# Feed-forward products of a two-layer encoder step: order of block loads, staged rows, low parts and casts

## The chip, the cores and the metric
One core of a Trainium2 chip runs the whole step as one program. The metric is the device time of an execution in microseconds (us); the figure of a kernel is the median of its runs.

## The reference, cut to what matters
The step computes 1152 tokens (1024 prompt, 8 x 16 sample) through two layers of width 1024. The change lies in the feed-forward stage of each layer, width 2816, all in float32:

```python
def _convffn(h, buf, w_up, conv_w, w_down):
    a = jnp.einsum('bld,df->blf', h, w_up)
    a, buf_new = _causal_dwconv(a, buf, conv_w)
    gate, up = jnp.split(a, 2, axis=-1)
    return jnp.einsum('blf,fd->bld', jax.nn.silu(gate) * up, w_down), buf_new
...
    f, new_fconv = _convffn(_rmsnorm(x, lp['norm2_g']), past['fconv'],
                            lp['ffn_w_up'], lp['ffn_conv_w'], lp['ffn_w_down'])
    x = x + f
```

`_causal_dwconv` is a causal convolution of width 3 along the tokens, for each column by itself.

## The kernel before, in words
`ffn_stages` writes five instruction streams by hand, one for each engine: TensorE (PE), ScalarE (ACT), VectorE (DVE), GpSimd (POOL) and SyncE (SP), which issues the DMAs. There is no planner: each stream runs in the order in which it is written, and semaphores hold it where it must wait.

**Pairs and products.** After two plain tiles the two large multiplications go in 32 steps, called pairs here, s = 0 to 31. Pairs 0 to 19 (s < UPS = 20) are of the up projection: each makes one gate tile and one up tile of 128 columns. Pairs 20 to 31 are of the down projection, in three groups of four (HK = 4); one group takes six tiles of activated rows. A pair is a 2 x 2 block product done with seven products in place of eight (Winograd's form). The weights' side has the blocks A11, A12, A22 and the sums S1, S2, S3, S4, which POOL makes from the raw blocks (`sum_of`). The moving side has the rows B11, B21, B22 and their sums T1 to T4. The seven products come in the order A11/B11, S1/T1, S2/T2, S4/B22, S3/T3, A12/B21, A22/T4. In the down half a new set of rows begins with each group; its sums T are made in the last pair of the group before, called a border (`BORDERS` = 19, 23, 27), partly from rows staged in SBUF ahead of time (`staged_rows`, and `ffn_up` and `ffn_old` reused as room for B21's).

**Split and whole.** A float32 product is made of three products of rounded parts: high by high, high by low, low by high. The high part is a cast by ACT (`high_of` for blocks, `cast_rows` and `cast_sum` for rows), the low part the rest, a subtraction by POOL (`low_of`) or, for rows, by DVE and POOL (`low_of_sum`, `low_of_rows`, `first_low`). Where the table `WHOLE` names a block, PE multiplies it unsplit, in full float32, and neither it nor its rows need their parts. So the first pairs, and the first one or two pairs of a group, leave time to split the rows. T1 to T4 of the up half get their low parts (`x_lows`) in pairs 1 to 4, one a pair: POOL does the first two of four slices and DVE the last two; PE waits for both (`rdy[t]`) in the first pair in which that product is split.

**Results.** ACT copies the first products of a pair out of PSUM (`keep_sum`: kept_sum_a, kept_sum_c, kept_sum_b); PE waits for these copies before its third, fourth and fifth product. DVE adds the rest to them (`join` in `upper_right`, `lower_right`, `upper_left`; `lower_left`), in the up half with the scale into the convolution's rows, in the down half into x. x itself has been spilled to HBM (`x_keep`), its room being used as T's source in the up half, and comes back with four loads in border 19 (`load_x`).

**What sets the order around the change.** SP works strictly in order: a wait holds everything behind it. For pair s + 2 it loads the raw blocks 22 (`load_22`, first in pair s's turn), 11 (`load_first_column`, which waits for all four sums of pair s + 1), 21 and 12. ACT in a pair: keep_sum 0, high part of the next pair's A11, keep_sum 1, keep_sum 2, then the other high parts and the casts of rows. In the trace the loads of blocks 11, 21, 12, 22 are L2363, L2366, L2371, L2376, staged rows L2393 and L2396, x L2409, act_keep's store L2380, o_fconv L2445.

```python
                        if s + 2 < PAIRS:
                            load_first_column(s + 2)
                            load_lower_left(s + 2)
                        if s == BORDERS[0]:
                            sp.wait_ge(ev, 4 * s + 4)
                            load_t(0, T4, 1, 0, border + 7)
                            for i in range(4):
                                load_x(i)
                        if s + 2 < PAIRS:
                            load_12(s + 2)
```

## Time and profile before
| | |
|---|---|
| median of 3 runs | 3347.17 us (3346.91 to 3351.79) |
| profiled execution, its own time | 3343.01 us |
| its span, first to last instruction | 3341.2 us |
| mean granted TensorE clock | 0.963 of full speed |
| PE busy | 3110.7 us, 93% |
| DVE busy | 2151.8 us, 64% |
| POOL busy | 1607.1 us, 48% |
| ACT busy | 1279.6 us, 38% |
| DMA, mean | 93 GB/s |

PE's share is that of its matmuls; weight loads overlap them and are counted apart. The products of the feed-forward stage run from 927 us to 1623 us in layer 0 and from 2568 us to 3262 us in layer 1, as the first and last of their matmuls start. Names in the rows are tiles: block_high and block_low are the parts of a block or sum of the weights, t_highs those of T, h_split the parts of rows B (and some of T's low parts), x_lows the low parts of T in the up half, raw, raw_down, raw_even and raw_odd the raw blocks. A line number is where the instruction is written in a helper, so most kinds have one line for all pairs. PE's lines are L2597 for whole products and L2601, L2603 and L2605 for the three parts of split ones; a whole matmul has two records. The granted clock (PEclk) is 1.00 at 2.4 GHz and 0.50 at 1.2 GHz.

### The profile page before, as it was taken

The page shows a single profiled execution, that of the slowest core. Times are in us where ns is not written, and L with a number is a line of the kernel's source. Part 1 is how long each engine was busy: PE and PEld are TensorE (multiplying, and loading weights), DVE is VectorE, ACT ScalarE, POOL GpSimd, SP SyncE. Part 2 cuts the span into 40 slices and gives each one's busy share as a digit, 9 for nine tenths or more (in the row PEclk, how much of TensorE's full clock was granted, in tenths as well). Part 3 has the DMA queues.
Part 4 walks back from the last instruction along what each step waited for, and adds up shares of the span by engine and source line. Part 5 has one row for each costly group of instructions (what it writes and reads, how often), then busy time and mean ns, then how long its engine had stood idle before and what let it go on. Part 6 is the DMA issues. An engine that isn't in the chain of part 4 may idle for free. (4 is left out here: it accounts for less than half of the span.)

```text
span 3341.2 us, 60988 instructions
## 1 busy us (share of the span) xinstructions
PE 3110.7 (93%) x24826; PEld 2862.7 (86%) x24826; DVE 2151.8 (64%) x3139; ACT 1279.6 (38%) x2379; POOL 1607.1 (48%) x1198
## 2 busy tenths in 40 slices
PE   7999998899999999989989999979899999998997
PEld 5988975688999999878988898648799999997886
DVE  5496464564578777766666855545627877777666
ACT  4254144233434444433333531532434434443332
POOL 3222120214578888667542212002246788886763
PEclk9999998799999999999999999978999999999998
DMA  5733231202212222522255322330021212226222
GB/s 188 197 114 107 81 121 43 85 4 76 72 55 84 76 74 72 183 93 81 76 184 162 105 73 90 100 121 9 24 86 61 75 69 77 73 73 213 88 74 77
DMA packets 194974, 310.50 MB, mean 93 GB/s; under 512 B 38212, under 2 KB 125508, under 8 KB 191624
## 3 DMA queue, kind: packets, MB, share of 16 engines
q1 hardware_dynamic: 192616, 303.46, 27.6%
q8 instruction: 198, 3.24, 0.4%
q10 hardware_dynamic: 2080, 3.15, 0.3%
q14 instruction: 80, 0.66, 0.1%
HBM read 214.24 MB, written 89.82 MB: 91 GB/s over the span
## 5 line engine op out<-in xcount | busy, mean ns | idle before, releaser
L2601 PE MATMUL PS<-t_highs,block_high 128*128 128x288 f32 x1480 | 438.4, 296 | 11.6 <-POOL block_low L2679 9.8
L260 POOL TENSOR_TENSOR w_split<-w_full,w_split 128x1024 fp32r<-128x1024 f32 (+1 forms) x76 | 191.0, 2514 | 533.9 <-ACT w_split L252 533.9
L2605 PE MATMUL PS<-t_highs,block_low 128*128 128x288 f32 x1480 | 438.8, 296 | 0.0
L265 PE MATMUL PS<-h_split,w_split 128*128 128x384 f32 x1152 | 411.3, 357 | 22.0 <-PEq L198 10.0
L2603 PE MATMUL PS<-h_split,block_high 128*128 128x288 f32 x1452 | 430.5, 296 | 0.0
L2601 PE MATMUL PS<-h_split,block_high 128*128 128x288 f32 x1260 | 380.9, 302 | 13.5 <-ACT kept_sum_c L2840 11.6
L267 PE MATMUL PS<-h_split,w_split 128*128 128x384 f32 x1152 | 391.2, 340 | 0.0
L266 PE MATMUL PS<-h_split,w_split 128*128 128x384 f32 x1152 | 390.3, 339 | 0.0
L2605 PE MATMUL PS<-h_split,block_low 128*128 128x288 f32 x1260 | 372.9, 296 | 0.0
L2603 PE MATMUL PS<-x_lows,block_high 128*128 128x288 f32 x1120 | 331.2, 296 | 0.0
L2679 POOL TENSOR_TENSOR block_low<-block_sum,block_high 128x512 fp32r<-128x512 f32 (+1 forms) x212 | 293.7, 1394 | 2.9 <-ACT block_high L2803 2.9
L2601 PEld LDWEIGHTS PS<-t_highs,block_high 128*128 128x128 f32 x1480 | 280.0, 189 | 13.2 <-POOL block_low L2679 13.2
L2679 POOL TENSOR_TENSOR block_low<-raw,block_high 128x512 fp32r<-128x512 f32 (+1 forms) x114 | 195.9, 1719 | 189.7 <-ACT block_high L2803 179.1
L2605 PEld LDWEIGHTS PS<-t_highs,block_low 128*128 128x128 f32 x1480 | 279.7, 189 | 0.0
L2603 PEld LDWEIGHTS PS<-h_split,block_high 128*128 128x128 f32 x1452 | 275.4, 190 | 1.8
L2803 ACT CAST block_high<-block_sum 128x512 fp32r<-128x512 f32 (+1 forms) x212 | 124.6, 589 | 361.0 <-POOL block_sum L2671 358.9
L265 PEld LDWEIGHTS PS<-h_split,w_split 128*128 128x128 f32 x1152 | 219.4, 190 | 41.5 <-issue 16.5
L2601 PEld LDWEIGHTS PS<-h_split,block_high 128*128 128x128 f32 x1260 | 238.0, 189 | 16.9 <-issue 14.9
L2605 PEld LDWEIGHTS PS<-h_split,block_low 128*128 128x128 f32 x1260 | 238.2, 189 | 0.0
L266 PEld LDWEIGHTS PS<-h_split,w_split 128*128 128x128 f32 x1152 | 219.2, 190 | 2.4
L267 PEld LDWEIGHTS PS<-h_split,w_split 128*128 128x128 f32 x1152 | 218.5, 190 | 0.0
L2603 PEld LDWEIGHTS PS<-x_lows,block_high 128*128 128x128 f32 x1120 | 211.4, 189 | 0.0
(521 smaller groups left out, 7901.6 us busy)
## 6 DMA issues: line engine op xcount, KB each, us to landing
raw<-in_w_up SPq DMA_DIRECT2D x120, 256.0 KB, 2.9
act_keep<-ffn_up SPq DMA_DIRECT2D x44, 576.0 KB, 2.8
w_full<-in_w_in SPq DMA_DIRECT2D x40, 512.0 KB, 3.4
kq_keep<-split_rows SPq DMA_DIRECT2D x128, 128.0 KB, 2.4
kq_row<-kq_keep SPq DMA_DIRECT2D x32, 512.0 KB, 4.2
x<-x_keep SPq DMA_DIRECT2D x2, 4608.0 KB, 16.9
x_keep<-x SPq DMA_DIRECT2D x16, 576.0 KB, 5.4
raw<-in_w_down SPq DMA_DIRECT2D x48, 192.0 KB, 3.0
```

What stands on the lines that cost most here:

```text
L260: pool.tensor_tensor(ws[:, slot_of(n), 1, 0:w], wf[:, n % WSLOTS, 0:w], ws[:, slot_of(n), 0, 0:w].bitcast(F32), ALU.subtract).then_inc(w_l ...
L265: pe.matmul(out, w_hi, a_hi, start=first, stop=False)
L266: pe.matmul(out, w_hi, a_lo, start=False, stop=False)
L267: return pe.matmul(out, w_lo, a_hi, start=False, stop=last)
L2601: pe.matmul(out[:, j], w_hi[i][:, w], moving(t, s, 0, k, cols), start=FRESH[i] and k == 0, stop=False, skip_group_check=True)
L2603: pe.matmul(out[:, j], w_hi[i][:, w], moving(t, s, 1, k, cols), start=False, stop=False, skip_group_check=True)
L2605: mm = pe.matmul(out[:, j], w_lo[i][:, w], moving(t, s, 0, k, cols), start=False, stop=k == inner(s) - 1, skip_group_check=True)
L2679: pool.tensor_tensor(w_lo[i][:, w], src[:, w], w_hi[i][:, w].bitcast(F32), ALU.subtract).then_inc(blo, 1)
L2803: act.copy(w_hi[i][:, w], src[:, w]).then_inc(bhi, 1)
```

## The change
- `WHOLE` gets a fifth entry: A22 of pair 4 is whole. T4's low part in the up half is first needed in pair 5, and its two halves come a pair later: POOL's in its turn for s = 6, waiting for pair 4's last product, DVE's at the start of pair 5's turn, ahead of `upper_right(5)`, in place of between `lower_right(4)` and `upper_left(4)`.
- SP: `load_12(21)` goes ahead of T4's rows and the four loads of x in border 19. The staged rows for group 1, the last store to act_keep and o_fconv go behind pair 23's blocks 11, 21 and 12 in the turn of pair 21.
- DVE: the low parts of T1 and T2 for a new group are made before the additions of the group's first pair (20, 24, 28), and in pair 20 around T4's sum.
- ACT: at borders 23 and 27 the rows B22 and B21 are cast right behind B11, within the border pair; T2's cast moves from the end of the border pair to behind keep_sum 0 of the next, and T3's from ahead of that copy to behind keep_sum 1.

```diff
-            WHOLE = {0: (S1, S2, S3, A22), 1: (S2, S3, A22), 2: (S3, A22), 3: (A22,)}
+            WHOLE = {0: (S1, S2, S3, A22), 1: (S2, S3, A22), 2: (S3, A22), 3: (A22,), 4: (A22,)}
...
-                        if s == UPS + 1:
-                            sp.wait_ge(cvd, 2 * FF_TILES)
-                            sp.wait_ge(kst, 2 * FF_TILES)
-                            load_staged_12(1)
-                            store_act(FF_TILES - 1)
-                            load_staged_22(1)
-                            sp.dma_start(d["o_fconv"][l], new[:, :, :]).then_inc(sout, 16)
...
                             load_lower_left(s + 2)
+                        if s + 2 < PAIRS:
+                            load_12(s + 2)
                         if s == BORDERS[0]:
                             sp.wait_ge(ev, 4 * s + 4)
                             load_t(0, T4, 1, 0, border + 7)
                             for i in range(4):
                                 load_x(i)
-                        if s + 2 < PAIRS:
-                            load_12(s + 2)
+                        if s == UPS + 1:
+                            sp.wait_ge(cvd, 2 * FF_TILES)
+                            sp.wait_ge(kst, 2 * FF_TILES)
+                            load_staged_12(1)
+                            store_act(FF_TILES - 1)
+                            load_staged_22(1)
+                            sp.dma_start(d["o_fconv"][l], new[:, :, :]).then_inc(sout, 16)
...
-                                    if t < B11 and s == t + 1:
+                                    if t < B11 and s == t + 1 + (t == T4):
                                         pe.wait_ge(rdy[t], 2)
...
                     def low_of_sum(t):
-                        pool.wait_ge(pdn, 7 * t + MOVING.index(t) + 1)
+                        pool.wait_ge(pdn, 7 * (t + (t == T4)) + MOVING.index(t) + 1)
...
-                        if s == 5:
+                        if s == 6:
                             low_of_sum(T4)
...
                         keep_sum(s, 0)
                         if after is not None and after >= 1:
-                            cast_sum(T3, after)
+                            cast_sum(T2, after)
...
                         if after == 0:
                             cast_rows(B21, 0)
-                            cast_sum(T3, 0)
+                        if after is not None:
+                            cast_sum(T3, after)
...
                         if border is not None and border >= 1:
                             cast_rows(B11, border)
+                            cast_rows(B22, border)
+                            cast_rows(B21, border)
...
                         if border is not None:
                             cast_sum(T1, border)
-                            cast_sum(T2, border)
                         if border == 0:
+                            cast_sum(T2, 0)
                             cast_rows(B22, 0)
...
-                        if border is not None and border >= 1:
-                            cast_rows(B22, border)
...
-                        if border is not None and border >= 1:
-                            cast_rows(B21, border)
...
                         f = s + PLAIN
+                        if s == 5:
+                            low_of_sum(T4, 4)
                         upper_right(s)
                         lower_right(s)
                         if s < 3:
                             low_of_sum((T1, T2, T3)[s], s)
-                        elif s == 4:
-                            low_of_sum(T4, 3)
...
                     t3_sum(0)
+                    s = UPS
+                    low_of_sum(T1, s)
                     t4_sum(0)
-                    s = UPS
+                    low_of_sum(T2, s)
                     upper_right(s)
                     lower_right(s)
-                    low_of_sum(T1, s)
                     upper_left(s)
-                    low_of_sum(T2, s)
...
                         step = (s - UPS) % HK
+                        if step == 0:
+                            low_of_sum(T1, s)
+                            low_of_sum(T2, s)
...
-                        if step == 0:
-                            low_of_sum(T1, s)
                         upper_left(s)
...
-                        if step == 0:
-                            low_of_sum(T2, s)
```

SP's queue, layer 0, from the turn of border 19 to that of pair 21. raw_10400 is block 11, raw_down block 21, raw_0 and raw_1 block 12, raw_even and raw_odd block 22. Before:

```order
L2363 DMA raw_10400<-in_w_down 128x3x128
L2366 DMA raw_down<-in_w_down 128x3x128
L2389 DMA t_raw<-act_keep 128x2x576
L2390 DMA t_raw<-act_keep 128x576
L2409 DMA x<-x_keep 128x4x576 x4
L2371 DMA raw_1_10404<-in_w_down 128x3x128
L2376 DMA raw_even<-in_w_down 128x3x128
```

The same place in the changed kernel:

```order
L2363 DMA raw_10400<-in_w_down 128x3x128
L2366 DMA raw_down<-in_w_down 128x3x128
L2371 DMA raw_1_10404<-in_w_down 128x3x128
L2389 DMA t_raw<-act_keep 128x2x576
L2390 DMA t_raw<-act_keep 128x576
L2409 DMA x<-x_keep 128x4x576 x4
L2376 DMA raw_even<-in_w_down 128x3x128
```

One request, block 12 of pair 21, moved ahead of the rows of T4 and the four loads of x.

SP's queue in the turn of pair 21, layer 0. Before:

```order
L2376 DMA raw_odd<-in_w_down 128x3x128
L2393 DMA staged_rows<-act_keep 128x3x576
L2380 DMA act_keep<-ffn_up 128x1152
L2396 DMA staged_rows<-act_keep 128x3x576
L2445 DMA out_o_fconv<-ffn_new 128x792
L2363 DMA raw_10400<-in_w_down 128x3x128
L2366 DMA raw_down<-in_w_down 128x3x128
L2371 DMA raw_1_10404<-in_w_down 128x3x128
```

In the changed kernel (o_fconv's line is another there):

```order
L2376 DMA raw_odd<-in_w_down 128x3x128
L2363 DMA raw_10400<-in_w_down 128x3x128
L2366 DMA raw_down<-in_w_down 128x3x128
L2371 DMA raw_1_10404<-in_w_down 128x3x128
L2393 DMA staged_rows<-act_keep 128x3x576
L2380 DMA act_keep<-ffn_up 128x1152
L2396 DMA staged_rows<-act_keep 128x3x576
L2472 DMA out_o_fconv<-ffn_new 128x792
```

The three blocks of pair 23 moved ahead of the two staged loads, the store and the output.

ACT at border 23 and the start of pair 24, layer 0: L2857 casts B11, L2860 B22, L2864 and L2865 B21, and each two rows of L2850 one of T1, T2, T3. Before:

```order
L2840 COPY kept_sum_b<-PS 128x576
L2857 CAST h_split<-h_raw 128x3x576
L2850 CAST t_highs<-h_raw 128x1152
L2850 CAST t_highs<-t_raw 128x576
L2850 CAST t_highs<-h_raw 128x1152
L2850 CAST t_highs<-t_raw 128x576
L2860 CAST h_split<-staged_rows 128x3x576
L2864 CAST h_split<-ffn_up 128x2x576
L2865 CAST h_split<-ffn_old 128x576
L2840 COPY kept_sum_a<-PS 128x576
```

In the changed kernel:

```order
L2840 COPY kept_sum_b<-PS 128x576
L2857 CAST h_split<-h_raw 128x3x576
L2860 CAST h_split<-staged_rows 128x3x576
L2864 CAST h_split<-ffn_up 128x2x576
L2865 CAST h_split<-ffn_old 128x576
L2850 CAST t_highs<-h_raw 128x1152
L2850 CAST t_highs<-t_raw 128x576
L2840 COPY kept_sum_a<-PS 128x576
L2850 CAST t_highs<-h_raw 128x1152
L2850 CAST t_highs<-t_raw 128x576
```

The casts of the rows come ahead of those of T1, and T2's comes behind the copy kept_sum_a of pair 24.

## Rows read from the trace of the kernel before

**Rows 1.** Page, busy times: us, share of the span, instructions.
```profile
PE 3110.7 (93%) x24826; PEld 2862.7 (86%) x24826; DVE 2151.8 (64%) x3139; ACT 1279.6 (38%) x2379; POOL 1607.1 (48%) x1198
```

**Rows 2.** Waits of PE: total us, times, longest us.
```profile
PE PS L2601 <- ACT kept_sum_c L2840: 11.6, 2, 5.9
...
PE PS L2601 <- POOL block_low L2679: 9.8, 4, 3.1
...
PE PS L2597 <- ACT kept_sum_a L2840: 8.3, 4, 2.1
```

**Rows 3.** Windows of pairs 3, 4, 5: stretch, us, busy by engine, PEclk, DMA.
```profile
core 0: us, PE busy (x) PEld busy (x) DVE busy (x) ACT busy (x) POOL busy (x), PEclk, DMA share, GB/s
1000.03:1023.21 23.18, 23.18 (x162) 22.16 (x161) 19.95 (x17) 10.37 (x17) 19.06 (x14) 1.00 0.21 72
1023.21:1050.53 27.32, 24.26 (x171) 24.01 (x169) 22.62 (x18) 10.17 (x20) 25.70 (x17) 0.94 0.32 111
1050.53:1072.79 22.26, 22.26 (x170) 22.26 (x169) 15.84 (x15) 8.69 (x15) 20.27 (x14) 1.00 0.21 75
```

**Rows 4.** Timeline, DVE and PE: start, us, instruction, idle time before it.
```profile
1042.06 3.57 DVE L3101 TENSOR_TENSOR x_lows<-x,t_highs 128x576 fp32r<-128x576 f32 x2
...
1045.73 0.37 PE L2601 MATMUL PS<-t_highs,block_high 128*128 128x288 f32 x1 [3.06 <-POOL block_low L2679]
...
1404.10 0.75 DVE L3112 TENSOR_TENSOR t_highs<-t_raw,t_highs 128x576 fp32r<-128x576 f32 x1
```

**Rows 5.** Windows of pairs 20 to 25, then pairs 21, 22 of layer 1.
```profile
1384.53:1404.68 20.15, 20.15 (x86) 15.80 (x85) 11.51 (x11) 12.15 (x18) 9.73 (x7) 1.00 0.96 352
1404.68:1430.42 25.74, 20.98 (x104) 17.37 (x103) 18.19 (x18) 5.83 (x10) 17.25 (x13) 0.93 0.16 47
1430.42:1455.71 25.29, 19.37 (x128) 19.11 (x127) 15.96 (x13) 5.31 (x10) 19.97 (x15) 0.87 0.62 201
1455.71:1472.39 16.68, 16.68 (x129) 16.68 (x128) 6.88 (x9) 4.98 (x6) 5.55 (x6) 1.00 0.25 76
1472.39:1494.86 22.47, 20.39 (x87) 15.72 (x85) 14.28 (x14) 12.93 (x19) 12.28 (x10) 1.00 0.09 27
1494.86:1513.99 19.13, 18.19 (x116) 16.53 (x115) 15.41 (x14) 3.97 (x7) 18.96 (x13) 1.00 0.15 42
3045.74:3070.64 24.90, 20.83 (x105) 17.88 (x103) 19.23 (x18) 5.83 (x10) 16.89 (x13) 0.93 0.19 61
3070.64:3094.97 24.33, 18.65 (x128) 18.39 (x127) 16.13 (x13) 5.31 (x10) 19.85 (x15) 0.86 0.65 215
```

**Rows 6.** DMA from 1389.5 to 1400: issues, KB each, median us to landing.
```profile
DMA packets 2091, 3.82 MB, mean 364 GB/s; under 512 B 89, under 2 KB 541, under 8 KB 2090
...
x<-x_keep SPq DMA_DIRECT2D x4, 1152.0 KB, 11.1
...
raw<-in_w_down SPq DMA_DIRECT2D x1, 192.0 KB, 13.1
```

**Rows 7.** Timeline, pairs 20 to 22: SP's issues, POOL and ACT.
```profile
1394.54 2.76 SPq L2371 DMA_DIRECT2D raw<-in_w_down  x1
...
1407.80 1.33 POOL L2671 TENSOR_TENSOR block_sum<-raw,block_sum 128x384 f32<-128x384 f32 x1 [5.50 <-PE PS L2605]
...
1413.34 0.37 SPq L2363 DMA_DIRECT2D raw<-in_w_down  x1
...
1416.04 0.51 ACT L2803 CAST block_high<-raw 128x384 fp32r<-128x384 f32 x1 [7.92 <-DMA raw<-in_w_down]
...
1434.05 0.57 SPq L2363 DMA_DIRECT2D raw<-in_w_down  x1
...
1442.68 0.51 ACT L2803 CAST block_high<-raw 128x384 fp32r<-128x384 f32 x1 [8.82 <-DMA raw<-in_w_down]
```

**Rows 8.** Timeline, pairs 24 and 25: ACT and DVE.
```profile
1479.67 0.63 ACT L2840 COPY kept_sum_a<-PS 128x576 f32<-128x576 f32 x1
...
1500.27 3.17 DVE L3121 TENSOR_TENSOR h_split<-staged_rows,h_split 128x1728 fp32r<-128x1728 f32 x1
```

## The prediction
> **What bounds the kernel now.** I read the page first: TensorE (PE) is busy 93% of the span, VectorE (DVE) 64% and GpSimd (POOL) 48% [rows 1]. So a time is won only where PE stands idle or runs at its lower clock. The list of PE's waits comes next. Among its longest are three that end in the feed-forward stage's product loop, 29.7 us in all: 11.6 us behind ScalarE's (ACT) copy kept_sum_c, 9.8 us behind a low part and 8.3 us behind the copy kept_sum_a [rows 2]. To see what each costs I cut the trace into windows at the first matmul of each pair s, in which the lost clock and the knock-on are counted too. Steady pairs of the up half take 22.26 us with PE busy throughout (pair 5), pair 4 takes 27.32 [rows 3]. In the down half a pair of seven whole products takes 20.15 us (pair 20) and one of seven split products 16.68 (pair 23); pairs 21, 22, 24 and 25 stand above what their products need [rows 5]. Pairs 28 and 29 repeat 24 and 25, and layer 1 repeats layer 0 but for pairs 21 and 22, which have rows of their own.
>
> **Pair 4 (A22 whole, T4's low part a pair later).** PE waits 3.06 us before the product A22/T4. The view names a POOL low part. But DVE's half of T4's low part runs from 1042.06 for 3.57 us, to 1045.63, and PE starts at 1045.73, so it is DVE that is late [rows 4]. It is placed behind the additions of the pair's fourth and fifth products, so it cannot end much sooner. After the wait the granted clock is 0.94 over the pair: at the lower level of 1.2 GHz in place of 2.4 for some 1.6 us (0.06 of 27.32). With the block whole, the product reads x itself and waits for no low part. Pair 4 then has the shape of pair 3, six split products and one whole, which takes 23.18 us [rows 3]. Pair 5 begins behind a whole product, which by what is left of pair 4 (27.32 - 22.26 - 3.06 - 1.6, some 0.4) costs at most 0.4 at the seam; I take 0.3. Pairs 4 and 5: now 49.58, then 23.18 + 22.56 = 45.74, so 3.8 us less. One cast of ACT and one subtraction of POOL go; neither engine is waited for here, so they count nothing.
> T4's low halves must now be done before A22/T4 of pair 5. DVE has to fit 3.57 us ahead of its additions of that pair. Its idle time is 6.4 us in pair 5 (22.26 - 15.84), 3.2 us in pair 3 (23.18 - 19.95), where act_keep's store stands on SP's queue behind a block that waits for the end of the pair; pair 5 now gets that order too. Between these the new wait is 0 (slack of pair 5) or up to the 3.1 us of today (nothing gained). I take 0.5, being nearest to pair 3: 3.57 - 3.2 = 0.4. Gain 3.3 a layer, **6.7 us** for two.
>
> **Pair 21 (one block asked for ahead of x).** The four loads of x (1152 KB each, a median 11.1 us to landing) go out first, and the block raw 12 of pair 21, issued at 1394.54, lands 13.1 us later, at 1407.6 [rows 6]. POOL, free from 1402.30 (1407.80 - 5.50), makes its sum S4 only then, and all behind it is 5.5 us late: the low part of S2 (PE's first wait), the sum S3, SP's request for pair 22's first block at 1413.34, which waits for that sum, ACT's cast of it at 1416.04 after 7.92 us idle, and behind that cast in ACT's order the copy kept_sum_c for which PE waits the second time [rows 7]. Asked for ahead of x, the block lands before POOL is free. S3 is then done about 1407.8, the request goes out 5.5 us sooner (1407.8), lands by 1410.5 as now (2.7 from request to cast), and the copy ends at 1411.6; PE wants it at 1404.68 + 3 x 2.4 = 1411.9. The margin is 0.3, so I leave no wait, but see the rivals. x lands some 0.5 us later (the block's 192 KB at the 364 GB/s of that stretch [rows 6]), and DVE's additions into x with it; but T1's low part, 0.75 us for its smaller half alone [rows 4], now runs in DVE's idle time before T4's sum, which covers that. Need of pair 21: 3 x 2.38 + 4 x 2.88 = 18.66, with the seam 18.9. Now 25.74 and 24.90 [rows 5]: 6.8 + 6.0 = **12.8 us**.
>
> **Pair 22 (staged rows behind all blocks).** From the start of the pair SP first issues two staged loads, a store and o_fconv, and only at 1434.05 the first block of pair 23; the cast of it starts at 1442.68, 8.6 us later, where 2.7 is usual (1413.34 to 1416.04) [rows 7]. The copy kept_sum_c is again behind that cast, and PE waits up to 5.9 us [rows 2]. With the blocks first the request goes out at about 0.8 us into the pair and its cast starts at 3.5; the copy is wanted at 3 x 2.4 + 0.2 = 7.4. The wait goes. Who is late next: the staged rows, by some 2 us. They are first read in pair 23, over 16 us after their issue, and the block issued behind them is there after 8.6 us: nothing. Need: 16.68 + 0.2 = 16.9; now 25.29 and 24.33: 8.4 + 7.4 = **15.8 us**.
>
> **Pairs 24 and 28 (rows cast a pair sooner).** ACT reaches kept_sum_a at 1479.67 straight from its casts, with no idle time before it [rows 8], and PE waits 8.3 us in four pairs. The casts of B22 and B21 move to the pair before, where ACT is busy 4.98 of 16.68 us, and T2's moves behind the copy. Only T1's cast is left ahead. It could not start before DVE's sum, so ACT is free well before the product A11 ends. Need: as pair 20, 20.15; now 22.47: 2.3 x 4 = **9.3 us**, of which 8.3 is the listed wait.
>
> **Pairs 25 and 29 (two low parts ahead of the additions).** DVE's subtraction of B22 starts at 1500.27 and takes 3.17 us, with T2's low part ahead of it [rows 8]; PE's S2/T2 waits for the one and S4/B22 for the other. In pair 24 DVE is idle 8.2 us (22.47 - 14.28), mostly before its first addition, and both low parts now go there. Need: 5 x 2.38 + 2 x 2.88 = 17.66, with the seam 17.8; now 19.13: 1.3 x 4 = **5.3 us**. Lower bound nothing, if the parts only fill up pair 24.
>
> **The sum.** 6.7 + 12.8 + 15.8 + 9.3 + 5.3 = 49.9 us. The profiled execution took 3343.01 us (span 3341.2), so 3293.1. The median of the three runs, 3347.17, stands 4.16 above the profiled one, so I forecast **3297** for the median. A measurement of this kernel tells 0.2% (6.7 us) from no change.
>
> **Rivals.**
> A. *The block comes no sooner.* If the raw 12 block issued ahead of x still lands with it, pair 21 stays as it is: 3297 + 13 = 3310. For it: all of x is in flight at once. Against: the block was issued last and landed last [rows 6]. Chance 0.05. The Trainium skill, page "DMA: Bandwidth & Descriptors", section "Two DMAs through the same engine are not ordered", says that descriptors start in order but that nothing orders completion over the engines; by that rule this rival could be had. Where the trace can be read, issue and landing keep their order here.
> B. *A smaller wait stays in pair 21.* The margin of 0.3 fails: x's tail holds up the first block of pair 22 by 2 to 3 us. Each layer gives back that and up to 1.6 of clock: 8 us, 3305. For it: the last of that batch lands at 1407.6 [rows 6], just when the request goes out. Chance 0.08.
> C. *T4's low part is late again, in pair 5.* A 576-column subtraction takes DVE 0.75 us where POOL is idle and 1.8 in pair 4 where POOL works [rows 4]. In pair 5 POOL does its own half of T4 at the same time. If DVE's half comes 3 us late, the old wait and its clock loss are back, one pair on: 4.2 a layer, 8 in all, 3305. Against: pair 5's 6.4 us of idle DVE. Chance 0.08. The Trainium skill, "SBUF — State Buffer", section "Who interferes with whom", says that a DVE operation with two SBUF inputs and a GpSimd operation that reads SBUF exclude each other for a whole instruction. The trace agrees in kind (0.75 against 1.8); by that rule each of the two subtractions can also wait out one of POOL's, which is this rival.
> D. *Slower: POOL's backlog does not drain.* With pair 4 no longer stretched, POOL does its T4 half in pair 5 at full pace. With such a half POOL needs 25.70 us of a pair [rows 3]. If contention kept it there, pairs 5 to 19 would each follow POOL at 25.7 and not 22.3: 3.4 x 15 x 2 = 103 us lost, 3400. It decides from 50 / 30 = 1.7 us a pair, so from a POOL load of 24.0. Against: pair 5 shows 20.27, which drains 2.0 a pair, and the half is done once. Chance 0.03, a third of it within 0.2%.
>
> **Numbers.** Forecast 0.76, A 0.05, B 0.08, C 0.08, D 0.03. All but D are faster than by 6.7 us: faster 0.97, same 0.01, slower 0.02. Range: down 1 for no new wait in pair 5, 3 for clock levels that fall otherwise once all is shifted (a loss of 1.6 was seen at one wait) and 4 for a median as good as the profiled execution, so 3289; up to A's 3310, which holds B or C with the runs' spread above the median (4.6).
>
> **What the profile after must show.** The waits behind kept_sum_c and kept_sum_a gone from PE's list; pair 4 at 23.2, pair 5 at 22.6 to 23.1, pair 21 at 18.9, pair 22 at 16.9, pair 24 at 20.2, pair 25 at 17.8; raw 12 of pair 21 landing under 4 us after issue; POOL's sum S4 without the 5.50 us of idle time. I am wrong if a wait over 1 us stands before A22/T4 in pair 5, before S4/B22 in pair 21 or 22, or if pairs 5 to 10 exceed 22.3.

## The result and the profile after

The changed kernel takes **3310.43 us** (median of four runs, 3305.48 to 3313.01), beside 3349.48 for the kernel before, run with it on the same chip (four runs, 3346.91 to 3354.91): a ratio of 0.988, 95% interval 0.9867 to 0.9893. It is faster, by 39 us where 50 were forecast, and 0.4 us above the forecast's upper end of 3310; the kernel before, run beside it, stands 2.3 us above the 3347.17 from which the forecast started. The profiled execution took 3305.48 us, its span is 3303.7 at a mean granted clock of 0.965.

The page's busy times, in the columns of [rows 1]:

```profile
PE 3099.9 (94%) x24810; PEld 2851.9 (86%) x24810; DVE 2164.6 (66%) x3139; ACT 1279.6 (39%) x2377; POOL 1622.8 (49%) x1196
```

Of PE's 37.5 us less of span only 10.8 are busy time (3110.7 to 3099.9); the rest is idle time. The list of PE's waits, as in [rows 2]:

```profile
PE PS L2597 <- DVE kept_sum_c L3165: 6.0, 2, 3.0
...
PE PS L2601 <- ACT kept_sum_c L2840: 3.1, 4, 0.8
...
PE PS L2601 <- DVE kept_sum_c L3165: 1.5, 2, 0.9
```

The three long waits of [rows 2] are gone. Three new lines took their place. The first is a cost for which the sum has no term: two waits of 3.0 us, one a layer, behind DVE's addition into kept_sum_c (L3165). The second is no remnant of the old waits behind ACT's copy: it is four waits of 0.7 to 0.8 us before S4/B22 in pairs 25 and 29. The third is a wait in pair 5 of each layer. To see where they stand I cut the trace at the first matmul of each pair. Pairs 4, 5, 20, 21, 22, 24 and 25 of layer 0, then 20, 21 and 22 of layer 1, columns as in [rows 3]:

```profile
1021.34:1044.30 22.96, 22.96 (x162) 22.12 (x161) 18.20 (x15) 9.40 (x18) 18.91 (x14) 1.00 0.21 72
1044.30:1067.89 23.59, 22.71 (x170) 22.46 (x169) 21.54 (x17) 7.67 (x15) 19.69 (x13) 1.00 0.31 107
1379.63:1403.03 23.40, 20.40 (x87) 15.71 (x85) 17.44 (x15) 12.25 (x19) 16.44 (x10) 1.00 0.88 321
1403.03:1421.82 18.79, 18.79 (x104) 16.27 (x103) 14.11 (x13) 5.86 (x10) 14.21 (x11) 1.00 0.15 43
1421.82:1438.69 16.87, 16.87 (x128) 16.82 (x127) 16.18 (x13) 3.98 (x7) 16.70 (x10) 1.00 0.82 275
...
1455.36:1475.52 20.16, 20.16 (x87) 15.80 (x85) 18.42 (x19) 9.32 (x14) 13.61 (x8) 1.00 0.10 30
1475.52:1494.33 18.81, 17.97 (x116) 16.51 (x115) 9.16 (x9) 4.70 (x9) 18.64 (x16) 1.00 0.15 43
3000.59:3026.69 26.10, 23.10 (x86) 17.43 (x85) 17.57 (x15) 12.26 (x18) 17.02 (x10) 0.88 0.78 287
3026.69:3045.74 19.05, 19.05 (x105) 16.44 (x103) 14.13 (x13) 5.86 (x10) 13.85 (x10) 0.99 0.14 41
3045.74:3062.61 16.87, 16.87 (x129) 16.82 (x127) 16.16 (x13) 3.88 (x7) 16.70 (x10) 1.00 0.85 272
```

Set against [rows 3, 5], and summed over both layers:

| pairs | forecast gain, us | measured |
|---|---|---|
| 4 and 5 | 6.7 | 6.4 (27.32 + 22.27 to 22.96 + 23.59, and to 22.96 + 23.31) |
| 20 | 0 | **-9.2** (20.15 to 23.40 and to 26.10) |
| 21 | 12.8 | 12.8 (25.74 to 18.79, 24.90 to 19.05) |
| 22 | 15.8 | 15.9 |
| 24 and 28 | 9.3 | 9.3 (22.47 to 20.15, four times) |
| 25 and 29 | 5.3 | **1.5** (19.13 to 18.8, 18.7, 18.7, 18.8) |
| 3 and the rest | 0 | -0.3 |
| sum | 49.9 | 36.4 |

Two terms are wrong: pair 20, of which the prediction gives no price at all, and pairs 25 and 29. Outside the product loops the two profiled executions differ by 1.2 us. In the runs below that part moves by up to 13 us between executions of kernels that don't differ there, so single totals don't tell a few us; the experiments are read by pairs.

SP and POOL around the new wait (SP's requests for block 12 of pair 21 and for block 11 of pair 22; POOL's sum S4 of pair 21), where [rows 7] had 1394.54, 1413.34 and 5.50 us of idle time:

```profile
1383.73 0.49 SPq L2371 DMA_DIRECT2D raw<-in_w_down  x1
...
1403.85 0.49 SPq L2363 DMA_DIRECT2D raw<-in_w_down  x1
...
1398.79 1.51 POOL L2671 TENSOR_TENSOR block_sum<-raw,block_sum 128x384 f32<-128x384 f32 x1
```

Block 12 landed at 1387.36, 3.6 us after its issue, and POOL has no idle time before S4. That step went as written. DVE in pair 20 shows what went wrong. The kernel before (L3166 is its addition into kept_sum_b and kept_sum_c):

```profile
1394.95 1.36 DVE L3127 TENSOR_TENSOR t_raw<-t_raw,h_raw 128x1152 f32<-128x1152 f32 x1 [6.37 <-issue]
...
1399.59 0.74 DVE L3166 TENSOR_TENSOR kept_sum_c<-kept_sum_c,PS 128x576 f32<-128x576 f32 x1
```

The changed kernel, DVE and then PE:

```profile
1390.34 1.40 DVE L3126 TENSOR_TENSOR t_raw<-t_raw,h_raw 128x1152 f32<-128x1152 f32 x1 [1.85 <-issue]
...
1393.34 2.35 DVE L3111 TENSOR_TENSOR h_split<-h_raw,t_highs 128x1152 fp32r<-128x1152 f32 x1
1395.61 1.96 DVE L3111 TENSOR_TENSOR t_highs<-t_raw,t_highs 128x576 fp32r<-128x576 f32 x1
1397.49 0.74 DVE L3165 TENSOR_TENSOR kept_sum_b<-kept_sum_b,PS 128x576 f32<-128x576 f32 x1
...
1399.37 0.74 DVE L3165 TENSOR_TENSOR kept_sum_c<-kept_sum_c,PS 128x576 f32<-128x576 f32 x1
...
1400.26 1.94 PE L2597 MATMUL PS<-t_raw,raw_even 128*128 128x288 f32 x7 [3.00 <-DVE kept_sum_c L3165]
```

T4's sum starts when T4's rows have landed (1394.87 before, 1390.26 now), 10.4 and 10.7 us into the pair. In the kernel before DVE went from it straight to the additions. Now T2's low part stands between, 2.35 + 1.96 us, and the last product of the pair, A22/T4, waits until kept_sum_c's addition has emptied its PSUM bank (the region of PE's output memory that the product writes).

### The profile page after: what moved, and what is told of

Read it like the earlier page. It is cut to its first block and busy times, and to the rows that moved or that the text cites. A ratio compares the mean times of both kernels' runs of the same rounds, so it can differ in the third digit from the quotient of the medians.

```text
span 3303.7 us, 60950 instructions
## 1 busy us (share of the span) xinstructions
PE 3099.9 (94%) x24810; PEld 2851.9 (86%) x24810; DVE 2164.6 (66%) x3139; ACT 1279.6 (39%) x2377; POOL 1622.8 (49%) x1196
## 5 line engine op out<-in xcount | busy, mean ns | idle before, releaser
L2601 PE MATMUL PS<-t_highs,block_high 128*128 128x288 f32 x1464 | 430.7, 294 | 1.5 <-DVE kept_sum_c L3165 1.5
L2605 PE MATMUL PS<-t_highs,block_low 128*128 128x288 f32 x1464 | 431.8, 295 | 0.0
L2679 POOL TENSOR_TENSOR block_low<-raw,block_high 128x512 fp32r<-128x512 f32 (+1 forms) x114 | 206.7, 1814 | 169.4 <-ACT block_high L2803 139.4
L252 ACT CAST w_split<-w_full 128x1024 fp32r<-128x1024 f32 (+1 forms) x78 | 82.1, 1054 | 324.9 <-PE PS L267 182.9
```

Source lines behind the costliest of these rows:

```text
L252: act.copy(ws[:, slot_of(n), 0, 0:w], wf[:, n % WSLOTS, 0:w]).then_inc(w_hid, 1)
L2601: pe.matmul(out[:, j], w_hi[i][:, w], moving(t, s, 0, k, cols), start=FRESH[i] and k == 0, stop=False, skip_group_check=True)
L2605: mm = pe.matmul(out[:, j], w_lo[i][:, w], moving(t, s, 0, k, cols), start=False, stop=k == inner(s) - 1, skip_group_check=True)
L2679: pool.tensor_tensor(w_lo[i][:, w], src[:, w], w_hi[i][:, w].bitcast(F32), ALU.subtract).then_inc(blo, 1)
```

## The experiments

The theories, by the letters that may stand in the expectations. **D** (not the rival D of the prediction): pair 20 waits because T2's low part stands ahead of DVE's additions. **Q**: it waits because of SP's new order, the block ahead of x. **M** (masking): pair 20's wait covers the waits of pair 21, whose block is then due later; its rival N: pair 21 was freed by T1's low part. **P**: in pairs 25 and 29 POOL, slowed by DVE's two low parts, is late with a sum on which SP's next request hangs, and ACT's copy stands behind the cast of that block. **E** and **F**: for pairs 24 and 28 either of the two moves of casts is enough (E), or it is the early casts of the rows B22 and B21 that count (F). Each of the first nine kernels ran once.

### Pair 20: T2's low part behind the additions

```diff
                     t4_sum(0)
-                    low_of_sum(T2, s)
                     upper_right(s)
                     lower_right(s)
                     upper_left(s)
+                    low_of_sum(T2, s)
```

> The changed kernel, with T2's low part of pair 20 back behind upper_left. Theory D (DVE's order): PE's 3.0 us wait before A22/T4 of pair 20 comes from T2's low part, 4.2 us long beside POOL's subtraction, standing ahead of lower_right's addition; here it goes, pair 20 takes 20.2 us in both layers (changed kernel: 23.40 and 26.10) and pair 21 stays at 18.8 to 19.0, so about 9 us less than the changed kernel. Rival Q (SP's order): T4's rows and x land later because a block goes ahead of them, and DVE's additions wait for that; then the wait stays at about 3 us.

It took 3303.37 us. Windows of pair 20 of each layer, and of pair 23 of layer 0; then PE's wait that is new, and ACT ahead of it:

```profile
1381.46:1402.07 20.61, 20.40 (x86) 15.72 (x85) 13.83 (x13) 12.71 (x19) 13.89 (x9) 1.00 0.94 341
3002.68:3023.22 20.54, 20.39 (x86) 15.71 (x85) 14.38 (x13) 12.26 (x18) 13.95 (x9) 1.00 0.97 351
...
1437.74:1455.97 18.23, 16.90 (x128) 16.70 (x127) 6.88 (x9) 9.02 (x13) 12.03 (x13) 1.00 0.33 105
```

```profile
PE PS L2601 <- ACT kept_sum_a L2840: 2.0, 2, 1.3
```

```profile
1441.98 0.51 ACT L2803 CAST block_high<-block_sum 128x384 fp32r<-128x384 f32 x1 [1.44 <-POOL block_sum L2671]
...
1443.22 0.63 ACT L2840 COPY kept_sum_a<-PS 128x576 f32<-128x576 f32 x1
```

The wait of 3.0 is down to 0.21 and 0.15 us, the two pairs 20 give back 2.8 and 5.6 us, and pair 21 stays at 18.80. D holds. Of the 8.4 us 2.5 return in pair 23 (18.23 and 17.56 for 16.67): POOL, which did 16.44 us of work in the longer pair 20 and does 13.89 here, is late with pair 23's sums, and ACT comes to kept_sum_a only behind their casts.

### Pair 20: x ahead of the block again

```diff
-                        if s + 2 < PAIRS:
-                            load_12(s + 2)
                         if s == BORDERS[0]:
...
                                 load_x(i)
+                        if s + 2 < PAIRS:
+                            load_12(s + 2)
```

> The changed kernel, with load_12(21) back behind T4's rows and x. Theory D: pair 20 keeps a wait of 2.6 to 3.0 us before A22/T4, and pair 21 gets its two waits back (25 us in place of 18.8). Rival Q: pair 20 goes back to 20.2 us. Either way pair 21 shows what asking for the block ahead of x is worth: 6 us a layer if the prediction's step holds.

It took 3309.70 us. Pairs 20 and 21 of layer 0, then pair 20 of layer 1:

```profile
1380.30:1406.40 26.10, 23.11 (x87) 17.43 (x85) 17.76 (x15) 12.24 (x18) 15.04 (x10) 0.88 0.80 288
...
1406.40:1425.49 19.09, 19.09 (x104) 16.48 (x103) 14.11 (x13) 5.86 (x10) 14.21 (x11) 0.98 0.15 42
3007.53:3029.40 21.87, 20.39 (x87) 15.71 (x85) 17.73 (x16) 12.91 (x20) 13.01 (x7) 1.00 0.95 342
```

Pair 20 still waits: 2.99 us in layer 0, and 1.48 in layer 1, less than D's 2.6 to 3.0. In layer 1 T4's sum starts 9.6 us into the pair, 1.1 sooner than in the changed kernel, and T2's low part takes 0.4 less. So when T4's rows land does move the wait, but SP's order is not its cause: Q falls, the more so as the next experiment but one has 3.00 in both layers with x ahead of the block. And pair 21 did not go back to 25.7: it takes 19.09, and 20.85 in layer 1, where a wait of 1.81 before S4/B22 is back. Pairs 20 and 21 of both layers take 87.9 us here and 87.3 in the changed kernel. The four kernels below that don't differ from the changed one in these pairs take 87.6 to 89.2 for them, so with the low part ahead of the additions the early block is worth nothing that can be read.

### Both together

```diff
-                    low_of_sum(T2, s)
...
+                    low_of_sum(T2, s)
```

T2's low part as in the first experiment and SP's order as in the second.

> The changed kernel with T2's low part of pair 20 back behind upper_left and block 12 of pair 21 back behind x. The run x_first gave pair 21 back only 0.3 and 1.8 us, though the prediction puts 6 a layer on that step. Theory M (masking): DVE's wait in pair 20 stood in front and gave POOL and SP the time; without it pairs 20 and 21 together take 44 to 46 us here, against 39.4 in t2_20. Rival N: the early block is worth next to nothing and pair 21 was freed by T1's low part moving ahead; then 39.4 to 40.5 us here too.

It took 3312.62 us. Pairs 20 and 21 of layer 0:

```profile
1380.08:1400.23 20.15, 20.15 (x86) 15.79 (x85) 14.24 (x14) 12.49 (x19) 12.23 (x7) 1.00 0.96 350
1400.23:1425.21 24.98, 21.00 (x105) 17.38 (x103) 17.16 (x15) 5.84 (x10) 16.95 (x13) 0.93 0.16 50
```

Pair 20 is free of waits and pair 21 has its two back (0.67 and 3.31 us in layer 0, where the kernel before had 1.43 and 3.33). The two pairs take 45.1 and 46.8 us, where with the early block (first experiment) they take 39.4 and 39.3: the edit that could not be read with the wait ahead of it is worth 13.1 us without it, the clock's part included. M holds. The kernel of the experiment before this one shows why: block 12 lands at 1403.67 in layer 0, before the longer pair 20 ends at 1406.40.

### The kernel before, with the low parts of pair 20 alone ahead

```diff
+                    s = UPS
+                    low_of_sum(T1, s)
                     t4_sum(0)
-                    s = UPS
+                    low_of_sum(T2, s)
                     upper_right(s)
                     lower_right(s)
-                    low_of_sum(T1, s)
                     upper_left(s)
-                    low_of_sum(T2, s)
```

> The kernel before, with the one edit of the change that I hold guilty: in pair 20 DVE makes T1's low part ahead of T4's sum and T2's behind it, ahead of the additions. In before x's four loads go first, so x is late anyway. If two low parts ahead of the additions are enough to make PE wait, a wait behind kept_sum_c comes into pair 20 (1 to 3 us, pair 20 at 21 to 26) and pair 21 loses about as much of its waits of 25.74 and 24.89 as pair 20 gains (the block lands at a fixed time after x): pairs 20 and 21 together 45 to 47, near the 45.9 and 45.0 of before. If the wait in pair 20 needs block 12 ahead of x (rival: SP's order), pair 20 stays at 20.15 and pair 21 at 25.7.

It took 3346.45 us. Pairs 20 and 21 of layer 0 and pair 20 of layer 1, and PE's wait:

```profile
1389.25:1412.65 23.40, 20.40 (x87) 15.72 (x85) 17.56 (x15) 12.26 (x18) 12.91 (x8) 1.00 0.88 320
3027.50:3053.61 26.11, 23.11 (x87) 17.43 (x85) 17.82 (x15) 12.39 (x19) 14.05 (x10) 0.88 0.80 288
1412.65:1431.85 19.20, 19.02 (x104) 16.30 (x103) 14.30 (x12) 5.97 (x10) 15.77 (x13) 1.00 0.14 42
```

```profile
PE PS L2597 <- DVE kept_sum_c L3166: 6.0, 2, 3.0
```

This edit by itself makes the same two waits of 3.0, the same 23.40 and 26.11, and it takes pair 21 from 25.74 to 19.20 though the block comes as late as ever (23.0 us into pair 20, 23.1 in the kernel before). I had expected the two pairs together at 45 to 47. They take 42.6 and 45.1: in layer 0 one wait of 3.0 in place of waits of 1.43 and 3.33 is 3.3 us better. So the 12.8 us of pair 21 in the changed kernel are no proof of the early block.

### Pairs 25 and 29: ACT's copy ahead of the cast

First the changed kernel, pair 25: POOL's low part beside DVE's low parts in pair 24, its sum S3, SP's request for block 11 of pair 26, ACT's cast of it and the copy behind, and PE:

```profile
1461.74 3.42 POOL L2679 TENSOR_TENSOR block_low<-raw,block_high 128x384 fp32r<-128x384 f32 x1 [9.86 <-DMA raw_down<-in_w_down]
...
1478.92 1.01 POOL L2671 TENSOR_TENSOR block_sum<-raw,raw_down 128x384 f32<-128x384 f32 x1
...
1479.95 0.37 SPq L2363 DMA_DIRECT2D raw<-in_w_down  x1
...
1482.69 0.51 ACT L2803 CAST block_high<-raw 128x384 fp32r<-128x384 f32 x1 [3.73 <-DMA raw<-in_w_down]
1483.11 0.63 ACT L2840 COPY kept_sum_c<-PS 128x576 f32<-128x576 f32 x1
...
1483.88 0.37 PE L2601 MATMUL PS<-h_split,block_high 128*128 128x288 f32 x1 [0.84 <-ACT kept_sum_c L2840]
```

POOL has no idle time to speak of between its low part and S3, and from there each step releases the next. The experiment cuts the last link:

```diff
-                        if behind:
+                        if behind and s not in (25, 29):
                             high_of(n, A11)
...
                         keep_sum(s, 1)
+                        if s in (25, 29):
+                            high_of(n, A11)
```

> The changed kernel, with ACT's keep_sum 1 ahead of the cast of the next pair's A11 in pairs 25 and 29. If ACT's strict order behind that cast is all that PE waits for in these pairs, pair 25 goes from 18.81 to 17.8 us and 4 us go in all. If SP's late request is felt elsewhere too, pair 26 grows from 16.89 by what is won.

It took 3308.03 us. ACT in pair 25, and the window of pair 25:

```profile
1487.02 0.64 ACT L2840 COPY kept_sum_c<-PS 128x576 f32<-128x576 f32 x1 [1.75 <-PE PS L2605]
1489.19 0.51 ACT L2803 CAST block_high<-raw 128x384 fp32r<-128x384 f32 x1 [1.53 <-DMA raw<-in_w_down]
```

```profile
1481.83:1499.57 17.74, 17.74 (x117) 16.48 (x115) 9.63 (x9) 4.81 (x9) 17.57 (x14) 1.00 0.16 45
```

17.74 in all four pairs, the 17.8 of the forecast; pairs 26 and 30 stay at 16.88. So PE waited for the copy's place in ACT's order.

### Pairs 24 and 28: the two low parts back behind the additions

```diff
-                        if step == 0:
-                            low_of_sum(T1, s)
-                            low_of_sum(T2, s)
...
+                        if step == 0:
+                            low_of_sum(T1, s)
                         upper_left(s)
...
+                        if step == 0:
+                            low_of_sum(T2, s)
```

> The changed kernel, with T1's and T2's low parts of pairs 24 and 28 back behind lower_right and upper_left. Pair 25 of the changed kernel still waits 0.7 to 0.8 us before S4/B22, for ACT's copy kept_sum_c behind the cast of pair 26's first block. Theory P: POOL is behind, because DVE's two low parts back to back hold up its work in pair 24 (a low part of 3.42 us where 1.00 is usual), so SP asks late; then here that wait goes and the old two (for T2's and B22's low parts, 0.45 and 0.49) come back, pair 25 about 19.1. Rival R: the shorter pair 24 alone leaves POOL and SP too little time; then the wait behind kept_sum_c stays here beside the old ones, pair 25 over 19.5.

It took 3317.46 us; it spends 10.8 us more than the changed kernel ahead of the first product loop, where the two don't differ. SP's request for block 11 of pair 26, and pair 25's window, which starts at 1489.87:

```profile
1490.69 0.49 SPq L2363 DMA_DIRECT2D raw<-in_w_down  x1
```

```profile
1489.87:1508.28 18.41, 17.98 (x117) 16.52 (x115) 14.70 (x13) 3.98 (x7) 18.24 (x13) 1.00 0.15 44
```

The request goes out 0.8 us into the pair, where in the changed kernel it is 4.4 (1479.95 - 1475.52), and the pair is 18.4 in all four places, 0.3 to 0.4 less than with the edit. The low part of POOL that took 3.42 us takes 1.43 here. P holds for the chain: moved ahead, DVE's parts cost more through POOL, SP and ACT than they saved. Its number missed: of the two old waits only that before S4/B22 came back (0.43), and pair 25 is at 18.41, not 19.1. So 2.9 us of the gain of pairs 25 and 29 (19.13 to 18.41, four times) came without the low parts, and their move took 1.4 of it back. Which other edit took the wait before S2/T2 away is not shown. The early casts are one candidate; but in the kernel before with the staged rows alone behind the blocks, which lacks them, pair 25 of layer 0 was once 18.40 too, behind a longer pair 24.

### Pairs 24 and 28: rows cast late again

```diff
-                            cast_rows(B22, border)
-                            cast_rows(B21, border)
...
+                        if border is not None and border >= 1:
+                            cast_rows(B22, border)
...
+                        if border is not None and border >= 1:
+                            cast_rows(B21, border)
```

T2's cast stays behind the copy kept_sum_a.

> The changed kernel, with the casts of B22 and B21 back behind T1's, T2's cast left where the change put it. Of the 5.2 us of casts then ahead of kept_sum_a in pairs 24 and 28 some 3.4 run after pair 24's start; theory E (either move is enough): the copy is done 0.7 us before PE wants it and pair 24 stays at 20.15. Rival F (the rows' casts are what counts): PE waits over 1 us before S2/T2 again and pair 24 takes over 21 us.

It took 3307.41 us; pairs 24 and 28 stay at 20.15, so F falls: the 9.3 us don't need the earlier casts of B22 and B21. What is left for them is the move of T2's and T3's casts, since with DVE's low parts back (the experiment above) these pairs are at 20.15 too; no run takes that move out, so whether the early casts alone would do as well is open. Pair 25 takes 19.07 in layer 0 (18.8 with the edit), and up to 19.35 in other kernels that don't differ there: nothing that can be read.

### The kernel before, with the staged rows alone behind the blocks

```diff
-                        if s == UPS + 1:
-                            sp.wait_ge(cvd, 2 * FF_TILES)
...
-                            sp.dma_start(d["o_fconv"][l], new[:, :, :]).then_inc(sout, 16)
...
                             load_12(s + 2)
+                        if s == UPS + 1:
+                            sp.wait_ge(cvd, 2 * FF_TILES)
...
+                            sp.dma_start(d["o_fconv"][l], new[:, :, :]).then_inc(sout, 16)
```

> The kernel before, with only the staged rows, the store and o_fconv behind pair 23's blocks. If this edit alone carries pair 22, it goes from 25.29 and 24.33 us to 16.9, all other pairs stay within 0.3 us of before, and about 16 us go in all. If pair 22 also needs pair 21 in time, it stays above 18.

It took 3331.49 us, 18 less than the kernel before beside it. Pair 22:

```profile
1434.23:1451.12 16.89, 16.89 (x129) 16.84 (x127) 16.20 (x13) 3.98 (x7) 16.72 (x10) 1.00 0.84 275
```

This edit carries the 15.9 us of pair 22 by itself. Pair 21 stays at 25.66 in layer 0; in layer 1 it takes 23.82 (24.89 before) at a granted clock of 1.00 where the kernel before had 0.93, with waits that add up to 4.5 us there (4.1 before). Pair 24 of layer 0 took 24.16 for 22.47 with the same wait of 2.08 us, at 0.93 for 1.00. Both go with the clock and not with the edit.

### Pair 4: A22 split again

```diff
-            WHOLE = {0: (S1, S2, S3, A22), 1: (S2, S3, A22), 2: (S3, A22), 3: (A22,), 4: (A22,)}
+            WHOLE = {0: (S1, S2, S3, A22), 1: (S2, S3, A22), 2: (S3, A22), 3: (A22,)}
...
-                        if s == 5:
-                            low_of_sum(T4, 4)
...
+                        elif s == 4:
+                            low_of_sum(T4, 3)
```

with T4's waits and POOL's half a pair sooner, as in the kernel before.

> The changed kernel without the whole A22 of pair 4: table, waits and T4's low parts as before. If pairs 4 and 5 hang on this alone, pair 4 is at 27.3 and pair 5 at 22.27 again, 3.0 to 3.3 us a layer more than the changed kernel, and its wait of 0.6 to 0.9 before A22/T4 of pair 5 is gone. No other pair should move by over 0.3 but pair 20, whose time hangs on the clock.

It took 3321.24 us. Pairs 4 and 5:

```profile
1021.11:1048.52 27.41, 24.24 (x170) 23.99 (x169) 22.72 (x18) 10.18 (x20) 25.69 (x17) 0.94 0.31 111
1048.52:1070.80 22.28, 22.28 (x171) 22.28 (x169) 15.91 (x15) 8.70 (x15) 20.30 (x14) 1.00 0.22 75
```

Against the changed kernel that is 3.1 us more in layer 0 and 3.3 in layer 1. Besides pair 20, pairs 24 and 25 of layer 1 moved by more than 0.3 (20.78 and 19.35); a 20.8 in pair 24 or 28 of one layer stands in two more of these kernels, so it is not this edit's.

### Putting it together

Three kernels try to keep the gains and drop the new waits. In the first (joins_first in the expectations), DVE does both joins of a pair (the additions into kept_sum_b and kept_sum_c that free PE's banks) ahead of what is made from them, in pairs 5 and 20, and ACT has the order of pairs 25 and 29 from above. The edit in pair 20 (that of pair 5 is of the same kind):

```diff
                     t4_sum(0)
+                    join(s, 3, 3, "z", 1)
+                    join(s, 4, 2, "x", 2)
                     low_of_sum(T2, s)
-                    upper_right(s)
-                    lower_right(s)
+                    dve.wait_ge(ev, 4 * s + 2)
+                    add_kept(s, 0, 1, 1)
+                    add_kept(s, 1, 1, 2)
```

> After with three orders changed. DVE in pair 5: both joins into kept_sum_b and kept_sum_c first, the scaled copies behind them. DVE in pair 20: T1's low part, T4's sum, then both joins, and only then T2's low part and the two additions into x. ACT in pairs 25 and 29: keep_sum 1 ahead of the next A11's high part. If PE waits in pair 20 only for the join into kept_sum_c, this join now ends at about 1397.1 on the clock of the profile after (T4's sum ends at 1395.6 less 2.35 of T2's low, plus 2 x 0.74), where PE wanted it at 1397.1: pair 20 takes 20.2 to 20.7 in both layers in place of 23.4 and 26.1, pair 21 stays at 18.8 to 19.0. Pair 5: 2.3 us of scaled copies leave the chain, the wait of 0.6 to 0.9 goes, 22.5 to 22.7. Pairs 25 and 29: 17.74. Pair 23 tells two causes apart: if its wait in t2_20 came from T2's late low part alone, it stays at 16.67; if it came from POOL having 3 to 6 us less time in pair 20, it is 17.5 to 18.3 as there. Sum against after: -8.6 (20), -1.8 (5), -4 (25/29), 0 or +2.5 (23): 12 to 14 us less, ratio to before 0.984 to 0.985 where after had 0.988. If theory is wrong that a join ahead of the scaled copies is enough (the kept copy of ACT is late instead), pair 5 stays at 23.3 and pair 20 over 22.

Median 3302.91 us of four runs (ratio 0.9874, 0.9852 to 0.9895). Pair 5 takes 22.48, pair 20 20.15 in both layers, pairs 25 and 29 17.74. Pair 6 is now 0.9 longer (23.1), pair 21 of layer 0 0.7, and pair 23 waits:

```profile
1439.05:1457.55 18.50, 16.91 (x129) 16.70 (x128) 6.88 (x9) 8.54 (x12) 12.31 (x13) 1.00 0.35 112
```

The second kernel (t2_late_joins) has the old order in pair 20 with T2's low part behind `upper_left`, and the rest of the first.

> After with the pair-5 and the pairs-25/29 changes of joins_first, but in pair 20 T2's low part behind upper_left as in t2_20, the additions in their old order. Pairs as there but for 20 and 23: 20 at 20.5 to 20.6, 23 at 17.6 to 18.2. Sum against after: -8.4 (20), +2.4 (23), -1.8 (5), -4 (25/29): 12 us less. Against joins_first it tells what the place of T2's low part is worth: 0 if POOL's backlog alone makes pair 23 wait, 2.4 more if T2's lateness does.

Median 3300.67 us (0.9868, 0.9848 to 0.9888). Pair 20 takes 20.15 and pair 23 18.33 and 18.30. Pair 23 waits wherever T2's low part stands, so it is not the lateness of T2 that makes it wait; what the two kernels share is the time that POOL lost. The third kernel takes the wait out at ACT:

```diff
-                        keep_sum(s, 0)
+                        if s != 23:
+                            keep_sum(s, 0)
...
+                        if s == 22:
+                            keep_sum(23, 0)
                         if behind:
                             high_of(n, S3)
```

> t2_late_joins with one more order on ACT: kept_sum_a of pair 23 ahead of the high parts of S3 and A12 of pair 23, which come late because POOL is behind. In t2_late_joins kept_sum_a was copied at 1451.81 straight behind these casts, while its product (A11/B11) ended by 1448.6 and PE wanted the copy at 1451.1. If ACT's order is what makes PE wait, the copy comes at about 1449.2, the wait of 1.4 us and its clock loss go, and pair 23 takes 16.67 in both layers in place of 18.3: 3.3 us less than t2_late_joins, ratio to before near 0.986. If POOL's backlog itself is the limit, the wait only moves: pair 23 or 24 keeps 1 us or more before a product whose low part is late (S3/T3 or A22/T4). All other pairs as in t2_late_joins (5 at 22.5, 20 at 20.15, 21 at 18.8, 25 and 29 at 17.74).

Median **3298.96 us** of four runs (3297.92 to 3300.78), the kernel before beside it 3350.01: ratio 0.9856, 0.9838 to 0.9874. Pairs 5, 20, 23 and 25 of layer 0:

```profile
1049.08:1071.56 22.48, 22.48 (x170) 22.43 (x169) 20.79 (x16) 7.69 (x15) 18.96 (x13) 1.00 0.32 112
...
1383.64:1404.34 20.70, 20.39 (x86) 15.71 (x85) 14.17 (x13) 12.39 (x19) 13.78 (x9) 1.00 0.96 350
...
1440.32:1456.98 16.66, 16.66 (x128) 16.66 (x127) 6.87 (x9) 7.87 (x10) 11.40 (x12) 1.00 0.33 104
...
1477.14:1494.88 17.74, 17.74 (x117) 16.48 (x115) 9.68 (x9) 4.80 (x9) 17.57 (x14) 1.00 0.16 45
```

POOL is nearly as busy in pair 23 (11.40 us for 12.18), yet PE no longer waits: it was ACT's order behind POOL's sums. Pairs 6 (22.61) and 22 (17.17) are still 0.3 us longer than in the changed kernel. From the first to the last product of each layer the two loops take 669.7 and 670.0 us, in the changed kernel 675.1 and 677.6, in the kernel before 695.4 and 693.6: 13.0 and 49.3 us less. Against the kernel before it is faster without doubt. Against the changed kernel the pairs say 13 us; the two ratios were measured in different sets and their intervals (up to 0.9874, from 0.9867) just touch, so the totals alone don't settle that.

## Why the prediction was right or wrong

**The direction and most terms were right.** Faster was given 0.97. Pair 4 came at 22.96 (23.18 forecast), pair 5 at 23.59 and 23.31 (22.6 to 23.1), with the new wait where it was looked for, before A22/T4: 0.88 and 0.61 us, 0.5 forecast. It was not T4's low part that was late there but the addition behind it; that the wait vanishes when the joins go ahead of the scaled copies (22.48) shows it. One sign of being wrong, pairs 5 to 10 over 22.3, contradicts the prediction's own 22.6 to 23.1 for pair 5; pairs 6 to 10 stay at 22.27. Pair 22, and pairs 24 and 28, are right to 0.1 us, and pair 22 was carried by the edit that was named. For 24 and 28 the early casts of B22 and B21, named first, are not needed; the moves of T2's and T3's casts, which the prediction names too in part, do it without them. One reading was wrong and changed no term: a mean of 0.94 over pair 4 between levels of 1.00 and 0.50 is 3.3 us at the lower level, which cost the 1.6 us, and not 1.6 us at that level.

**The step that failed first** is in the part on pair 21: "but T1's low part ... now runs in DVE's idle time before T4's sum, which covers that". For T1 this is so. T2's low part was priced only for pairs 24 and 28, where DVE's idle time covers it; in pair 20 it comes behind T4's sum, which starts with the landing of T4's rows half-way into the pair, and behind it DVE has no idle time before PE needs the bank. The row that would have told it lay in the trace of before: T4's sum from 1394.95 and the addition into kept_sum_c done at 1400.33, when PE wanted the bank at 1401.98, where it began A22/T4 without a wait. That is a slack of 1.65 us, against two subtractions of 4.3 us beside POOL; the difference, and T4's rows 0.3 us later in the pair, are the 3.0 of the wait. Even at 2.1 us, what two such subtractions take with POOL idle (1.35 + 0.75, from 1402.84 in pair 20 of the kernel before), they would not have fitted. Measured cost: 9.2 us, the clock's part included; 9.7 to 11.1 in the four other kernels with the same order there.

**The second** is "Need: 5 x 2.38 + 2 x 2.88 = 17.66, with the seam 17.8" with its 5.3 us for pairs 25 and 29. The need was right to 0.1 us, as 17.74 in four later kernels shows. But the low parts that were moved into DVE's idle time of pair 24 ran beside POOL, stretched its low part to 3.42 us, and what POOL lost came out at SP's request, ACT's cast and PE. The prediction asked who waits for DVE, and not who shares its time. What came was 1.5 of 5.3: 2.9 that the low parts had no hand in, less 1.4 that their move cost.

**Pair 21's 12.8 us were measured to the tenth, and that is luck in part.** Its mechanism is shown (the block landing 3.6 us after issue, no idle time at POOL), and with T2's low part out of the way the early block is worth 13.1 us. In the changed kernel it is worth nothing that can be read, because the wait in pair 20 covers what it saves: pair 21 comes to 19.20 without it where the low parts of pair 20 alone are ahead. Terms were added that don't add: 12.8 and -9.2 together are the 3.6 us that pairs 20 and 21 really gained.

**The rivals.** A, that the block comes no sooner, was wrong: issue and landing kept their order in the batch again (issued ahead of x, landed first, the last of x at 1402.99). The rule of the Trainium skill, page "DMA: Bandwidth & Descriptors", section "Two DMAs through the same engine are not ordered", allows another order; no run here shows one. B, a smaller wait left in pair 21, did not come: with pair 20 at 20.15 in both layers (the second of the last three kernels) pair 21 takes 18.80 without one. The 0.5 us in layer 0 of the first of these three stand before S2/T2, behind another copy. C named the place and the kind of the wait in pair 5, but 0.6 to 0.9 us in place of 3. D, POOL's backlog in pairs 5 to 19, did not come: pairs 6 to 19 stay at 22.27. The total fell on A's number, 3310, by luck: two waits that no rival lists stood in pair 20.

**C's mechanism came in pair 20 and 24 instead.** T1's low part takes 1.36 + 1.56 us in pair 20, T2's 2.35 + 1.96 beside POOL's first_low, and POOL's own low part in pair 24 takes 3.42 for 1.43. The Trainium skill, "SBUF — State Buffer", section "Who interferes with whom", says that a DVE operation with two SBUF inputs and a GpSimd operation that reads SBUF contend, and that the lock is an exclusive one; the rows agree in kind and both ways, since here POOL pays as well as DVE. The prediction weighed this at pair 5 alone, where it cost least.

## What to carry to other kernels

When an operation is moved ahead on an engine, price it at every place at which the moved code runs, the first time around too, against the slack between the last thing that engine must wait for (here a landing) and the next thing another engine wants from it. Gains of waits that follow each other in the same chain don't add: a wait that is put in upstream hides what was saved downstream, and a part that measures as worth nothing may be worth 13 us once the wait ahead of it is gone. And an in-order engine should do first what frees another's bank, and only then what merely uses the value: two such swaps and two moved copies gave back what the change had lost.

## What was not expected of the hardware

The same wait costs different times. PE waited 3.00 us before A22/T4 of pair 20 in both layers, with the same work around it; in layer 0 the pair took 23.40 at a granted clock of 1.00, in layer 1 26.10 at 0.88, that is with 2.7 us more of PE busy time (23.10 for 20.40). In layer 1 the clock fell to the level of 1.2 GHz during the wait and was at 2.4 GHz again 0.5 us after the end of the pair. Putting in the wait alone gave the same pair of numbers, 23.39 and 26.11. Over all the kernels this wait measured 2.99 to 3.01 us in nine places: three times the pair took 23.4, twice 25.1, four times 26.1, in either layer. So it was with 2.3 us before A22/T4 of pair 4 in layer 1: 25.05 at 1.00 in one kernel, 26.49 at 0.94 in another, from the same code there. What decides it is open. A wait of this length should be priced at itself up to twice itself, and an experiment that leaves one in place can't be read to less than 3 us a place.
